# Weights of the first pass cast to bf16 by the DMA, and the row gains applied to the rows

### What is the reference?

```python
def rmsnorm(x, g):
    xf = x.astype(jnp.float32)
    r = xf * lax.rsqrt(jnp.mean(xf * xf, axis=-1, keepdims=True) + EPS)
    return (r * g.astype(jnp.float32)).astype(x.dtype)

def layer(x, conv_hist, ...):
    h = rmsnorm(x, g_mix)
    z = h @ w_in + b_in                          # 1024 x 4096: a_lin, a_gate, u, v, g_a, g_b
    ...
    glu = a_lin * jax.nn.sigmoid(a_gate)
    yc = depthwise_causal(concat(conv_hist, glu), w_dw, b_dw)          # 31 taps
    y_a = jax.nn.silu(layernorm(yc, ln_a_g, ln_a_b)) @ w_a_out + b_a_out
    vn = layernorm(v, ln_v_g, ln_v_b)
    y_b = (u * spatial_gating(vn, w_s, b_s)) @ w_b_out
    x = x + (g_a * y_a + g_b * y_b) @ w_o
    h2 = rmsnorm(x, g_ffn)
    gu = h2 @ w_ffn_in                           # 1024 x 5632
    return x + (jax.nn.silu(gu[..., :D_FF]) * gu[..., D_FF:]) @ w_ffn_out

# after the layer: y = rmsnorm(x, g_final), for the prompt and for the sample rows
```

### Which lines change?

- The first load of each piece is no longer staged. GpSimd issues DMAs (two for each piece) that read f32 from DRAM and write bf16 into the ring slot. The conversions on ScalarE and GpSimd are gone.
- SyncE stores each slot to the scratch as before GpSimd did; a slot is filled anew when it is read and stored.
- g_mix and g_ffn are no longer in the weights. They are broadcast to 128 partitions (two tiles of 1024 f32), and the normalization of a row tile, a tensor_scalar before, is a scalar_tensor_tensor that multiplies by 1/rms and by g.
- xst is free from the start: the rows of pass 1 are loaded into it at the beginning and go through the DMA transpose, no longer through TensorE; the rows of pass 2 are loaded between the pieces fi2 and fi3 of pass 0.
- To make room, some small tiles share memory (hst with glf, bsb with sgt, vrows with vnf), t2 is gone, and the diagonal matrices of the convolution in pass 0 lie partly in usb.

```diff
         gfb = sb("gfb", [128, D], F32)
-        vrows = sb("vrows", [128, 128], F32)
+        gnb = [sb("gmb", [128, D], F32), sb("gffb", [128, D], F32)]
...
-        FIRST_OF = {}
-        for g, (t, name) in enumerate(LOADS):
-            FIRST_OF.setdefault(name, g)
-
-        def converted(g):
-            return FIRST_OF[LOADS[g][1]] == g
-
-        CONV_LAST = max(FIRST_OF.values())
+        def keep_pass(name):
+
+            return -1 if name in ("a_gate", "a_lin") else 0
+
+        def cast(g):
+            return LOADS[g][0] <= keep_pass(LOADS[g][1])
+
+        def kept(g):
+            return LOADS[g][0] == keep_pass(LOADS[g][1])
+
+        KEEP_OF = {LOADS[g][1]: g for g in range(len(LOADS)) if kept(g)}
+        CAST_LAST = max(g for g in range(len(LOADS)) if cast(g))
...
+        def cast_parts(g):
+
+            s = stage_of(g)
+            if len(s["cols"]) == 2:
+                return [(0, s["nk"], w0, wn, i * wn) for i, (w0, wn) in enumerate(s["cols"])]
+            w0, wn = s["cols"][0]
+            h = s["nk"] // 2
+            return [(0, h, w0, wn, 0), (h, s["nk"], w0, wn, 0)]
+
         def ring_landed(g):
-            return 16 * sum(1 for h in range(g + 1) if h % 4 == g % 4 and not converted(h))
-
-        def wout_done(g):
-
-            return 16 * sum(1 for h in range(min(g, CONV_LAST) + 1)
-                            if h % 4 == g % 4 and converted(h))
+
+            return 16 * sum(2 if cast(h) else 1 for h in range(g + 1)
+                            if h % 4 == g % 4 and cast(h) == cast(g))
+
+        def landing(g):
+            return (d_cast if cast(g) else d_ring)[g % 4]
+
+        def kept_done(g):
+
+            return 16 * sum(1 for h in range(g + 1) if h % 4 == g % 4 and kept(h))
...
-                if converted(g):
-                    h = PIECES[PIECES_OF[STAGE_NO[name]][-1]]
-                    pe.wait_ge(cvp, h["pool"])
-                    pe.wait_ge(cva, h["act"])
-                else:
-                    pe.wait_ge(d_ring[g % 4], ring_landed(g))
+                pe.wait_ge(landing(g), ring_landed(g))
...
-                if t == 0:
-                    for m, i in tiles(1)[:2]:
-                        to_hT("xT", m, i)
...
+            def x_transposes(t):
+
+                for m, i in tiles(t):
+                    act.wait_ge(s_htm[0], tcnt(m, i))
+                    act.dma_start_transpose(out=hT[t % 2][:, :, tcol(m, i)],
+                                            in_=htm[:, HSLOT["xT", m, i] % 4, :]).then_inc(d_xT, 16)
 
             act.wait_ge(c_mem, 3)
             act.dma_start(out=wdwr[0:KW, :], in_=w_dw).then_inc(d_wdw, 16)
+            act.dma_start(out=gnb[0][:], in_=g_mix.partition_broadcast(128)).then_inc(d_gm, 16)
...
-                    for m, i in tiles(1)[:2]:
+                    for m, i in tiles(1):
                         square(0, m, i)
-                    root(0, tiles(1)[:2])
-                    for m, i in tiles(1)[:2]:
-                        from_hT("xT", m, i)
-                    load_x1(1)
+                    root(0, tiles(1))
...
-                    if 0 < t < NIT - 2 and 5 <= s < 9:
+                    if t + 2 < NIT and 5 <= s < 9:
                         square(0, *tiles(t + 2)[s - 5])
-                if t == 0:
-                    convert_to(CONV_LAST)
...
                 src = x_tile(m, i) if which == 0 else xa[:, k, :]
-                dve.tensor_scalar(out=htm[:, g % 4, :], in0=src, scalar1=rs_[:, which, k:k + 1],
-                                  scalar2=None, op0=ALU.mult).then_inc(s_htm[which], 1)
+                dve.scalar_tensor_tensor(out=htm[:, g % 4, :], in0=src, scalar=rs_[:, which, k:k + 1],
+                                         in1=gnb[which][:], op0=ALU.mult,
+                                         op1=ALU.mult).then_inc(s_htm[which], 1)
...
             def load_xst(t):
 
-                if t == 2:
-                    pool.wait_ge(cvp, PIECES[-1]["pool"])
-                    pool.wait_ge(cva, PIECES[-1]["act"])
-                else:
+                if t > 1:
                     pool.wait_ge(s_htm[0], tcnt(*tiles(t - 1)[-1]))
                 pool.dma_start(out=xst[:], in_=rows_of(xs, xp, ITERS[t][0])).then_inc(d_xst, 16)
 
-            def convert(g):
...
+            def cast_in(g):
 
                 if g >= 4:
                     s_, v_ = slot_read(g - 4)
                     pool.wait_ge(s_, v_)
-                    if converted(g - 4):
-                        pool.wait_ge(d_wout[g % 4], wout_done(g - 4))
+                    if kept(g - 4):
+                        pool.wait_ge(d_wout[g % 4], kept_done(g - 4))
...
+                for k0, k1, w0, wn, at in cast_parts(g):
+                    r0 = (s["k0"] + k0) * 128
+                    src = dram_in[s["src"]][r0:r0 + (k1 - k0) * 128, w0:w0 + wn]
+                    pool.dma_start(out=slot_view(g)[:, k0:k1, at:at + wn],
+                                   in_=src.rearrange("(k p) n -> p k n", p=128)).then_inc(
+                                       d_cast[g % 4], 16)
...
+            for g in range(4):
+                cast_in(g)
+            load_xst(1)
             pool.wait_ge(d_late, 16 * 3)
             pool.affine_select(out=wsn[:], in_=wsn[:], pattern=[[0, 4], [-1, 128]],
                                compare_op=ALU.is_ge, fill=0.0, base=0,
                                channel_multiplier=1).then_inc(l_mask, 1)
-            pool.wait_ge(ev_["cst"], 1)
-            convert(0)
-            convert(1)
-            store_weights(0)
-            convert(2)
-            store_weights(1)
-            pool.wait_ge(d_wss, 16 * 4)
-            pool.affine_select(out=wsn[:], in_=wsn[:], pattern=[[0, 4], [-1, 128]],
-                               compare_op=ALU.is_ge, fill=0.0, base=0,
-                               channel_multiplier=1).then_inc(l_mask2, 1)
-            convert(3)
-            store_weights(2)
-            held = 3
-            for g in range(4, CONV_LAST + 1):
+            for g in range(4, CAST_LAST + 1):
                 if g == 6:
+                    pool.wait_ge(d_wss, 16 * 4)
+                    pool.affine_select(out=wsn[:], in_=wsn[:], pattern=[[0, 4], [-1, 128]],
+                                       compare_op=ALU.is_ge, fill=0.0, base=0,
+                                       channel_multiplier=1).then_inc(l_mask2, 1)
                     store_state(0)
-                if converted(g):
-                    store_weights(held)
-                    convert(g)
-                    held = g
-            store_weights(held)
+                if LOADS[g] == (0, "fi3") and NIT > 2:
+                    load_xst(2)
+                if cast(g):
+                    cast_in(g)
 
             for t in range(NIT):
-                if t + 2 < NIT:
+                if 0 < t < NIT - 2:
                     load_xst(t + 2)
...
-            def stage_in(g):
...
             def ring_in(g):
                 s = stage_of(g)
                 w = s["nk"] * s["ncol"]
                 s_, v_ = slot_read(g - 4)
                 sp.wait_ge(s_, v_)
-                if converted(g - 4):
-                    sp.wait_ge(d_wout[g % 4], wout_done(g - 4))
-                f = FIRST_OF[s["name"]]
-                if g <= CONV_LAST + NSTAGE + 2:
-                    sp.wait_ge(d_wout[f % 4], wout_done(f))
+                if kept(g - 4):
+                    sp.wait_ge(d_wout[g % 4], kept_done(g - 4))
+                f = KEEP_OF[s["name"]]
+                if LOADS[g][0] == LOADS[f][0] + 1:
+                    sp.wait_ge(d_wout[f % 4], kept_done(f))
                 sp.dma_start(out=ring[:, g % 4, 0:w], in_=wscr[s["idx"], :, 0:w]).then_inc(
                     d_ring[g % 4], 16)
...
+            def keep(g):
+
+                s = stage_of(g)
+                w = s["nk"] * s["ncol"]
+                sp.wait_ge(d_cast[g % 4], ring_landed(g))
+                sp.dma_start(out=wscr[s["idx"], :, 0:w], in_=ring[:, g % 4, 0:w]).then_inc(
+                    d_wout[g % 4], 16)
+
+            held = None
+            for g in range(len(LOADS)):
+                if g == 3:
+                    sp.wait_ge(l_zero2, 1)
+                    for q in range(4):
+                        sp.dma_start(out=wsn[32 * q:32 * q + 32, :, 32 * q:32 * q + 32],
+                                     in_=w_s[:, 0:32, 0:32].rearrange("g t s -> t g s")).then_inc(
+                                         d_wss, 16)
+                if not cast(g):
                     ring_in(g)
-                if late is not None:
-                    ring_in(late)
-                    late = None
+                if held is not None:
+                    keep(held)
+                    held = None
+                if kept(g):
+                    held = g
```

More of the change, by code:

```diff
@@ L60 @@
 TAPS = KW * 4
[L63 to L84, removed]
 def build_program(n_prompt=SEQ // TP):
@@ L267, in build_program @@
         d_wss = sem("d_wss")
+        d_cast = [sem("d_cast%d" % i) for i in range(4)]
```

(123 more changed lines are left out.)

77 lines of the change are left out of this document (16 added, 61 removed).

### What did one profiled run look like?

One profiled execution on the slowest core, in us unless ns is written; L12 is line 12 of the kernel. 1 busy time (PEld: TensorE's weight loads), 2 busy tenths in 40 slices (PEclk: granted clock), 3 DMA queues, 4 the chain that ended last, 5 costly groups with the idle time before them and its releaser, 6 DMA issues.

```text
span 3527.2 us, 52825 instructions; the slowest of 8 cores (3519.1 to 3527.2 us)
## 1 busy us (share of the span) xinstructions
PE 3363.8 (95%) x16963; PEld 1578.4 (45%) x16963; DVE 2425.5 (69%) x4106; ACT 1254.0 (36%) x2035; POOL 233.4 (7%) x251
## 2 busy tenths in 40 slices
PE   6778799999999999999999999999999999999987
PEld 3434344444444444444444444444444444444433
DVE  3336668768686876868687786868677686867731
ACT  5544252433424243332524333242423324242421
POOL 4336200000000000000000000000000000000000
PEclk9998999999999999999999999999999999999999
DMA  7769964735556474555646465565646456554533
GB/s 223 254 191 285 262 209 147 230 144 187 189 165 211 157 228 148 191 186 161 215 161 217 154 188 186 164 213 161 218 145 213 163 166 210 162 190 153 200 109 112
DMA packets 196467, 658.46 MB, mean 187 GB/s; under 512 B 71549, under 2 KB 94661, under 8 KB 140903
## 3 DMA queue, kind: packets, MB, share of 16 engines
q1 hardware_dynamic: 105296, 508.18, 42.7%
q0 software_dynamic: 29808, 127.98, 10.5%
q10 hardware_dynamic: 61095, 18.93, 3.1%
HBM read 575.82 MB, written 64.53 MB: 182 GB/s over the span
## 4 chain that ended last, share of the span: by engine, by line
PE 78%; ACT 7%; DMA 5%; DVE 4%; issue 4%; POOL 1%; ACTq 0%; SPq 0%; DVEq 0%; POOLq 0%
PE ps L525 50%; PE ps L767 16%; PE ps L713 3%; PE ps L653 3%; PE ps L727 3%; ACT junk L828 2%; DMA xst<-w_ffn_in 2%; PE ps L704 2%; DVE xa L1315 2%; DMA xst<-w_ffn_out 1%; PE ps L575 1%; ACT RR L848 1%; DVE st L1148 1%; DMA xst<-w_in 1%; POOL ring L1397 1%
## 5 line engine op out<-in xcount | busy, mean ns | idle before, releaser
L525 PE MATMUL ps<-hT,ring 128*128 128x512 bf16 (+1 forms) x9792 | 2062.0, 372 | 51.7 <-ACT sgt L1053 31.0
L525 PEld LDWEIGHTS ps<-hT,ring 128*128 128x128 bf16 x9792 | 933.8, 98 | 1139.2 <-issue 82.3
L1101 DVE SCALAR_TENSOR_TENSOR acc<-gl,wcol,acc 128x512 f32<-128x512 bf16 x1740 | 1203.6, 752 | 0.3 <-issue 0.3
L767 PE MATMUL ps<-ring,RR 128*128 128x512 bf16 x2860 | 619.9, 379 | 1.2 <-POOL ring L1401 1.2
L1053 ACT ACTIVATE sgt<-ps 128x512 bf16<-128x512 f32 (+1 forms) x374 | 215.2, 578 | 841.9 <-PE ps L525 831.6
L1331 DVE TENSOR_TENSOR RR<-ps,sgt 128x512 bf16<-128x512 f32 (+1 forms) x374 | 247.9, 667 | 319.5 <-PE ps L525 191.2
L767 PEld LDWEIGHTS ps<-ring,RR 128*128 128x128 bf16 x2860 | 279.9, 98 | 338.5 <-issue 1.4
L828 ACT ACTIVATE junk<-xa 128x1024 bf16<-128x1024 f32 x135 | 142.5, 1056 | 445.3 <-DVE xa L1344 239.9
L848 ACT ACTIVATE RR<-ps,vcol 128x512 bf16<-128x512 f32 x340 | 216.1, 668 | 202.9 <-PE ps L525 202.1
L727 PE MATMUL ps<-ring,hT 128*128 128x512 bf16 x1040 | 229.9, 382 | 5.4 <-DVE hT L1307 5.4
L1466 POOL DMA_DIRECT2D yp<-xa x64 | 34.6, 540 | 2833.5 <-DVE xa L1139 2833.5
(11 more groups left out here) (141 smaller groups left out, 1904.9 us busy)
## 6 DMA issues: line engine op xcount, KB each, us to landing
ring<-wscr SPq DMA_DIRECT2D x405, 1024.0 KB, 6.1
yp<-xa POOLq DMA_DIRECT2D x64, 512.0 KB, 8.2
xa<-xp POOLq DMA_DIRECT2D x15, 2048.0 KB, 14.0
xst<-xp POOLq DMA_DIRECT2D x14, 2048.0 KB, 22.8
wscr<-ring POOLq DMA_DIRECT2D x27, 1024.0 KB, 9.7
ring<-wscr SPq DMA_DIRECT2D x30, 768.0 KB, 5.3
xst<-w_ffn_in SPq DMA_DIRECT2D x88, 256.0 KB, 6.6
xst<-w_in SPq DMA_DIRECT2D x32, 512.0 KB, 8.2
```

Of the source, the lines that this page charges most:

```text
L525: ins = pe.matmul(psf(b, width(m)), lhsT=W[:, kc, w0:w0 + 128], rhs=h[:, kc, cols(m)], start=(kc == 0), stop=(kc == 7))
L767: ins = pe.matmul(psf(b), lhsT=RR[:, j, tcol(m, i)], rhs=W[:, kk, :], start=(j == 0), stop=(j == NJ - 1))
L1101: dve.scalar_tensor_tensor(out=ycsb[:, cc, 0:TP] if k == KW - 1 else a, in0=src, scalar=w, in1=a, op0=ALU.mult, op1=ALU.add).then_inc(s_cv ...
```

### What were the times without the change?

| | us |
|---|---|
| median of 3 runs | 3583.55 (3528.41 to 3743.45) |
| the profiled execution, its own time | 3529.07 |
| its span in the profile, slowest core | 3527.2 |
| span of the 8 cores | 3519.1 to 3527.2 |

### Did it help?

Slower: a run takes 0.63% more time than it did.

The changed kernel is a little slower: the ratio of its time to that of the kernel before is 1.0063, with a 95% interval of 1.0045 to 1.0082. Its undisturbed executions took 3552.1 to 3553.6 us; those of the kernel before, from 3524.6 us. The plain medians (3665.07 and 3536.27 us) also hold executions in which the cores of a die ran at a lower granted clock, and the profiled execution of the changed kernel is one of them (span 3930.5 us, granted clock 0.87), so times are compared among undisturbed executions, and from that profile only cores 0, 1, 4 and 5 are read, up to 1250 us.

A forecast was written before the change was run, and what follows sets the result against it. TensorE was taken to bound 15 of 16 passes, mostly transfers the end of the first; 3527 - 45 + 31 = 3513 us, with 2 us more in the prologue and the run's own 2 us about 3517 us, range 3475 to 3585.

The forecast's parts named there:

- gain of 45 us in the first pass: First pass: smoother loading four ring slots ahead, two loads off the chain and 15 us more gain about 45 us.
- loss of 31 us in the passes behind it: Normalizations in front of the feed-forward: four per pass, 757 to 1279 ns each, add 2.1 us in each of 15 passes.
- all 35.3 us of waiting before: In front of the feed-forward: TensorE already waits 35.3 us for the chain in the whole run, so there is no slack.
- two loads on the chain: First pass: the 13.35 us wait for the weights of v and 19.17 us for the rows of pass 2 go.
- 15 us for prefetched pieces and conversion gaps: First pass: four prefetched pieces and conversion gaps give 15 us of the gain.
- took the bytes as unchanged: First-pass weight transfers: 3.15 MB per piece as before, 11 us at 286 GB/s, so no halving, only smoother loading.
- The half rate: First pass: casting transfers sustain half the rate, costing 100 us more, giving 3660 us; slower by over 2% had chance 0.15.

### Why was the prediction wrong?

It forecast 3517 us, 0.3% under the kernel before, as a gain of 45 us in the first pass less a loss of 31 us in the passes behind it. Measured were 3553 us, 0.6% (0.45 to 0.82%) more than before. The sign came out wrong because most of that gain failed to appear, 11 us in place of 45; that the loss was 38 us and not 31 is the smaller part.

**The main cause of the slowdown** is the second operand in the normalization of the rows in front of the feed-forward. With this alone added, the kernel before became 1.0% slower (3577.26 us in the profiled execution, 38 us more from the start of pass 1 to the end); with it alone taken back, the changed kernel became 1.2% faster than it was (32 us by the medians of the undisturbed executions, 41 by the ratios to the kernel before) and 0.5% faster than the kernel before.

**The chain: mechanism right, size too small.** The prediction said that four normalizations per pass, each 757 ns, would take 1279 ns, that they are links of a serial chain (adds on VectorE, square and root on ScalarE, reciprocal and normalization on VectorE, then the adds of the next tile), and that TensorE already stood at its end. This was so: the operation takes 1285 ns, the last transposes behind it wait 2.67 us where it was 0.55, and with the second operand alone added TensorE's waits for these rows from 400 us on rose from 14.3 to 45.7 us. (The prediction read all 35.3 us of waiting before as a sign that there was no slack in the passes; 21.0 us of it fell in the first pass. The 14.3 us behind it, under 1 us a pass, bear out the same.) The Trainium skill, page "VectorE: DVE Perf Modes", section "The perf-mode tier table", has tensor_scalar on f32 in SBUF at twice the base rate and tensor_tensor at the base rate, because the second tensor takes the second read port. The operation here is a scalar_tensor_tensor, which reads two tensors as well, and 757 against 1285 ns for 1024 f32, a factor of 1.7, points the same way. The term was sized at 2.1 x 15 = 31 us and measured 38. The missing part is the clock: in many passes the idle time of 2.7 us is followed by some microseconds in which the granted clock is 0.5, and such a pass takes 207.4 us where the others take 205.7; before it was 204.0. So a pass without the dip grew by 1.7 us, less than the 2.1 forecast, and with it by 3.4; with the second operand alone ten of fourteen passes on one core were of the longer kind, which makes about 24 us for the chain and 15 for the clock.

**The first pass: the step that failed.** The gain was put at 45 us: two loads on the chain (13.35 and 19.17 us) taken as waits that are gained in full, and 15 us for prefetched pieces and conversion gaps that stood on no row. The first of the two was no wait for the weights of v: TensorE worked on them meanwhile and lost 11.7 us behind it; behind the second it lost 13.8. That makes 25.5 us in place of 32.5, and on the quickest core of the changed kernel two other waits, of 17.7 and 5.3 us, took their place. Even so the quickest core gained 42 us (pass 1, the second of the sixteen passes, starts at 397.9 us, before at 440.3), but the time is that of the slowest core. In an undisturbed execution of the changed kernel the cores ended between 3520.3 and 3551.0 us. As a core with this normalization needs about 3122 us from the start of pass 1 to the end (with the DMA transposes issued later, 3536.0 - 413.8 on one core, 3511.2 - 387.8 = 3123 on another), the slowest started it at about 3551 - 3122 = 429 us, an estimate, 11 us earlier than before. With the loss of 38 us this gives 3527 - 11 + 38 = 3554 us; as the 429 is worked back from the measured 3551, that is bookkeeping and no second proof. The spread between the cores was 8 us before (3519.1 to 3527.2); nothing in the prediction allowed for it to grow. Two things ate the gain:

- ScalarE issues the four DMA transposes of the rows of pass 1 in the middle of the first pass, in front of the convolution's normalization. With the DMA engines full of weights, three of these issues took 17.6 us on one core, and TensorE waited 14.1 to 20.9 us, depending on the core, for the rows behind them. The prediction did not price this at all: it looked at what moved off ScalarE, not at what was put into its order. Issued after the Silu of the convolution branch instead, they left no wait behind them, and the kernel became 0.7% faster (14 us by the medians, 23 by the ratios, uncertain by 15).
- The transfers of the weights. The prediction took the bytes as unchanged and priced the cast like a plain load. In the trace's packet records a plain load of a row of 1 KB f32 takes 57 to 60 ns of one DMA engine and of 2 KB 108 to 113 ns, means of the eight cores (kernel before); with the cast the same rows take 68 to 72 and 118 to 124 ns (changed kernel). So the cast costs about 10% more for the long rows and 20% for the short ones. The medians, 46 and 84 ns plain and 60 and 98 with the cast, differ by 14 ns a row; for 22528 short and 15872 long rows on 16 engines that is an estimate of 34 us more of every engine's time in the first pass, and 23 us by the means of one core. The half rate that the prediction named as the strongest way to a slower kernel did not come about.

  But the engines were nearly full before (a DMA share of 0.95 to 0.97 from 250 to 400 us), and so there was little for deeper prefetch to win; and a slot still has to be stored before it is filled anew, so that a cast of some 30 us and a store of 9 to 12 us follow each other. On the last undisturbed core of the changed kernel one such store took 28.8 us, and with the plain normalization, and with the transposes issued later, the core that was last had one of 27.2 and one of 23.3 us.

  With half of the casts left out pass 1 started at 365 to 371 us on all cores, the cores ended within 10.4 us, and the kernel was 2.0% faster than the changed kernel (58 us by the medians, 72 by the ratios). The Trainium skill, page "DMA: Bandwidth & Descriptors", section "Issuing engines are not separate DMA queues", says that transfers end up on the same 16 engines whoever starts them; the trace agrees: with GpSimd, SyncE and ScalarE all issuing, the DMA share reads 1.11 to 1.17 in the changed kernel's feed-forward on core 0, more than the engines' whole time, so transfers of several queues share engines.

What was right besides: both loads are off the chain, and with the conversions the waits of 31.0 us in all for the feed-forward's Silu on ScalarE have gone, which the prediction did not name; TensorE works 49.0 of 50 us from 250 to 300 us instead of 29.0.

What stays open: why, after the same idle time, the clock falls in one pass and not in the next; why one store on one core takes 23 to 29 us; and what the rule that a slot is stored before it is filled anew costs, since no kernel changed that alone.

### What carries over to other kernels?

A scale that is folded into weights costs nothing per pass; moved to the rows it costs in every pass, and if the operation is a link of a chain that the bottleneck waits for, its whole growth times the number of links and passes is lost, with whatever the clock adds after a longer idle spell. A transfer on the chain is not a wait of the bottleneck: read what TensorE did meanwhile before its length is booked as a gain. Before a gain in a stage that is run once is set against it, ask what the slowest core gains, not the one in the trace, above all where shared transfers bound the stage. And an instruction that only issues a transfer can hold its engine for microseconds when the DMA engines are full: put it where that engine has nothing to do.

### What did the runs show of the hardware that was not expected?

- After an idle time of TensorE of about 2.7 us the granted clock fell to 0.5 in some passes, about 3 us long, at a price of 1.7 us; with 0.55 to 0.9 us idle, as in the kernel before, the passes kept 204.0 us.
- Issuing a DMA transpose took 1.3 us at the median and up to 13.7 us on core 1, the long ones in the first pass with the DMA engines full; from issue to landing it was 8.0 us at the median and 30.7 at most.
- A casting transfer took 10 to 20% more time of a DMA engine than a plain load of the same f32 rows, by the medians 14 ns more for a row of 1 KB and of 2 KB alike.
- In three kernels the core that began pass 1 last (in one of them the last of the undisturbed cores) had one store of at most 1 MB to DRAM that took 23 to 29 us, where those on the other cores' chains took 9 to 12.
